# Expert weights laid on the partitions in runs of 8192 bytes

### What does this kernel compute?

```python
def grouped_moe(x, router_w, router_b, w_gate, w_up, w_down):   # x (256, 1024)
    scores = sigmoid(x @ router_w)                              # (256, 16)
    biased = scores + router_b                                  # 4 groups of 4 experts
    expert = top 2 experts of the best group, gate = their scores, normalised to a sum of 1
    for e in range(16):
        xr = rows of x whose token chose e
        hdn = silu(xr @ w_gate[e]) * (xr @ w_up[e])             # (rows, 512)
        y[rows] += gate * (hdn @ w_down[e])                     # w_gate, w_up 1024 x 512, w_down 512 x 1024
```

### Which lines change?

Before, partition p of a buffer held the weight rows p, p + 128, p + 256, ..., each row a run of its own: 2048 bytes for gate and up, 4096 bytes for down. Now it holds neighbouring rows. In each half of 512 rows of gate or up, partition p has the rows 4p to 4p + 3, one run of 8192 bytes; of down it has two runs of two rows. The order of the buffer becomes gate, then up. Since the sum over channels may be taken in any order, the gather now picks the X columns 4m + c for chunk c, a step of 4 floats, and the turn of H picks every second column. The two lines left out of the diff rename the axes of WGU[1] where it is used as flat spare memory.

```diff
--- before.py
+++ after.py
@@ -98,7 +98,7 @@
         self.X = sb("X", [P, NT, D])
         self.XT = sb("XT", [P, NC, SEQ])
         self.LN = sb("LN", [P, 2 * D])
-        self.WGU = [sb(f"WGU{b}", [P, NC, 2, FF]) for b in range(2)]
+        self.WGU = [sb(f"WGU{b}", [P, 2, NC, FF]) for b in range(2)]
         self.WD = [sb(f"WD{b}", [P, NF, D]) for b in range(2)]
         self.M = sb("M", [P, 16384])
         self.SC = sb("SC", [P, 2656])
@@ -187,8 +187,9 @@
 
     rows = slice(half * NC // 2, (half + 1) * NC // 2)
     for j, name in enumerate(("moe_w_gate", "moe_w_up")):
-        w = k.ins[name].rearrange("l e a b -> (l e) a b")[bass.ds(layer * NE + e, 1)].rearrange("o (k p) n -> p (o k) n", p=P)
-        eng.dma_start(to[:, rows, j, :], w[:, rows, :]).then_inc(loaded[half].h, 16)
+        w = k.ins[name].rearrange("l e a b -> (l e) a b")[bass.ds(layer * NE + e, 1), half * HALF:(half + 1) * HALF, :]
+        eng.dma_start(to[:, j, rows, :].rearrange("p q n -> p (q n)"), w.rearrange("o (p q) n -> p (o q n)", p=P)) \
+           .then_inc(loaded[half].h, 16)
 
 
 def load_gate_up(k, eng, layer, e, to, loaded):
@@ -199,12 +200,13 @@
 def load_down(k, eng, layer, e, to, loaded):
 
     w = k.ins["moe_w_down"].rearrange("l e a b -> (l e) a b")[bass.ds(layer * NE + e, 1)]
-    eng.dma_start(to[:, :, :], w.rearrange("o (k p) n -> p (o k) n", p=P)).then_inc(loaded.h, 16)
+    w = w.rearrange("o (c r) n -> (o c) r n", c=2).rearrange("c (p q) n -> p c (q n)", q=2)
+    eng.dma_start(to[:, :, :].rearrange("p (c q) n -> p c (q n)", c=2), w).then_inc(loaded.h, 16)
 
 
 def third_buffers(k):
 
-    return (k.M[:, 0:8192].rearrange("p (c j n) -> p c j n", c=NC, j=2),
+    return (k.M[:, 0:8192].rearrange("p (j c n) -> p j c n", c=NC, j=2),
             [k.M[:, 8192 + 4096 * b:12288 + 4096 * b].rearrange("p (f n) -> p f n", f=NF) for b in range(2)])
 
 
@@ -525,8 +527,8 @@
             pe.wait_ge(self.xg_ready.h, self.xg_ready.at(2 * n + 1))
         for c in range(4):
             for t in range(NT):
-                ch = (4 * half + c) * P
-                last = k.nc.tensor.matmul(k.bank[4][:, c * P:(c + 1) * P], k.X[:, t, ch:ch + P], T["sel"][:, t, :],
+                channels = k.X[:, t, half * HALF:(half + 1) * HALF].rearrange("p (m q) -> p q m", q=4)[:, c, :]
+                last = k.nc.tensor.matmul(k.bank[4][:, c * P:(c + 1) * P], channels, T["sel"][:, t, :],
                                           start=(t == 0), stop=(t == NT - 1))
         last.then_inc(self.gathered.h, 1)
 
@@ -542,7 +544,7 @@
                 pe.wait_ge(half.h, half.at(count))
             for c in range(2):
                 last = k.nc.tensor.matmul(k.bank[6][64 * c:64 * c + 64, :], self.T["XG"][:, kk, 64 * b:64 * b + 64],
-                                          weights[:, kk, :, 256 * c:256 * c + 256], start=(kk == 0), stop=(kk == NC - 1),
+                                          weights[:, :, kk, 256 * c:256 * c + 256], start=(kk == 0), stop=(kk == NC - 1),
                                           skip_group_check=True)
             if kk == NC // 2 - 1:
                 last.then_inc(self.up_half[b].h, 1)
@@ -555,7 +557,7 @@
         if b == 1:
             pe.wait_ge(self.selT_ready.h, self.selT_ready.at(n + 1))
         for j in range(2):
-            last = k.nc.tensor.transpose(k.bank[5][:, 256 + j * P:256 + (j + 1) * P], T["H"][:, j * P:(j + 1) * P], k.ident)
+            last = k.nc.tensor.transpose(k.bank[5][:, 256 + j * P:256 + (j + 1) * P], T["H"].rearrange("p (m q) -> p q m", q=2)[:, j, :], k.ident)
         if b == 0:
             for t in range(NT):
                 last = k.nc.tensor.transpose(k.bank[5][:, t * P:(t + 1) * P], T["gsel"][:, t, :], k.ident)
```

More of the change, by code:

```diff
@@ L963, in attention @@
     dram = k.ins["bias_table"]
-    spare = k.WGU[1].rearrange("p c j n -> p (c j n)")
+    spare = k.WGU[1].rearrange("p j c n -> p (j c n)")
     BIAS = spare[:, 0:AH * SPAN]
@@ L1229, in gdn_tiles @@
     r["WH"] = [M[:, 3072 * x:3072 * x + 3072].rearrange("p (c j n) -> p c j n", c=NC, j=3) for x in range(2)]
-    r["WZ"] = k.WGU[1].rearrange("p c j n -> p (c j n)").rearrange("p (c n) -> p c n", c=NC)
+    r["WZ"] = k.WGU[1].rearrange("p j c n -> p (j c n)").rearrange("p (c n) -> p c n", c=NC)
     r["Z"] = M[:, 6144:8192].rearrange("p (t n) -> p t n", t=NT)
```

### What does the profiler show before the change?

The page is one execution under the profiler, slowest core; times in us unless marked ns, Lnnn a source line. Parts: engine busy times, 40 slices in busy tenths (PEclk is TensorE's granted clock), DMA queues, the critical chain, the costliest instruction groups (busy, mean ns, idle before and its releaser), DMA issues. The chain is left out here.

```text
span 2101.5 us, 25948 instructions
## 1 busy us (share of the span) xinstructions
PE 1924.8 (92%) x10195; PEld 1190.7 (57%) x10195; DVE 640.7 (30%) x1728; ACT 381.8 (18%) x947; POOL 16.4 (1%) x20
## 2 busy tenths in 40 slices
PE   6999988899997989999989899998899988999995
PEld 5899986444343744444336444335899987444432
DVE  0755652311112252111122311112655552211112
ACT  1332231201001231101010210102321332110110
POOL 0000000000000000000000000000000000000000
PEclk9999999999999999999999999999999998999998
DMA  6411412678994816879987678994501303487995
GB/s 168 147 31 30 161 51 91 258 293 325 395 394 196 300 45 236 311 270 394 394 339 260 254 292 327 393 394 135 170 11 50 140 21 139 186 327 268 394 394 192
DMA packets 239646, 482.04 MB, mean 229 GB/s; under 512 B 11689, under 2 KB 64537, under 8 KB 239562
## 3 DMA queue, kind: packets, MB, share of 16 engines
q1 hardware_dynamic: 239562, 480.88, 62.5%
HBM read 479.77 MB, written 1.08 MB: 229 GB/s over the span
## 5 line engine op out<-in xcount | busy, mean ns | idle before, releaser
L544 PE MATMUL bank<-WGU,SC 128*64 128x512 f32 x1920 | 427.5, 595 | 39.7 <-DMA WGU<-moe_w_up 37.0
L544 PEld LDWEIGHTS bank<-WGU,SC 128*64 128x64 f32 x1920 | 133.1, 137 | 305.4 <-issue 247.8
L574 PE MATMUL bank<-WD,SC 128*64 128x512 f32 x896 | 204.4, 598 | 4.9 <-DVE XT L626 4.9
L1398 PE MATMUL bank<-XT,M 128*128 128x256 f32 x768 | 184.0, 394 | 25.8 <-ACT WD L1653 10.0
L1398 PEld LDWEIGHTS bank<-XT,M 128*128 128x128 f32 x768 | 148.8, 199 | 48.6 <-issue 25.8
L626 DVE COPY XT<-bank 64x512 f32<-64x512 f32 x128 | 88.1, 689 | 280.9 <-PE bank L574 280.0
L620 DVE TENSOR_TENSOR SC<-SC,bank 128x256 f32<-128x256 f32 x64 | 26.9, 421 | 476.5 <-ACT SC L597 476.5
L529 PEld LDWEIGHTS bank<-SC,X 128*128 128x128 f32 x1024 | 119.2, 192 | 35.3 <-issue 22.7
L529 PE MATMUL bank<-SC,X 128*128 128x128 f32 x1024 | 128.5, 279 | 8.5 <-DVE SC L615 5.8
L585 PE MATMUL bank<-XT,SC 128*128 128x512 f32 x256 | 118.4, 605 | 5.9 <-DVE XT L626 5.9
L597 ACT ACTIVATE SC<-bank 128x256 f32<-128x256 f32 x64 | 24.6, 384 | 545.6 <-PE bank L544 545.6
(11 more groups left out here) (244 smaller groups left out, 1991.8 us busy)
## 6 DMA issues: line engine op xcount, KB each, us to landing
WGU<-moe_w_gate SPq DMA_DIRECT2D x120, 1024.0 KB, 14.0
WGU<-moe_w_up SPq DMA_DIRECT2D x120, 1024.0 KB, 14.0
WD<-moe_w_down SPq DMA_DIRECT2D x56, 2048.0 KB, 12.8
M<-a_w_in SPq DMA_DIRECT2D x48, 512.0 KB, 5.9
M<-moe_w_down SPq DMA_DIRECT2D x8, 2048.0 KB, 18.9
WGU<-a_w_in SPq DMA_DIRECT2D x2, 4096.0 KB, 15.8
M<-moe_w_gate SPq DMA_DIRECT2D x8, 1024.0 KB, 10.3
M<-moe_w_up SPq DMA_DIRECT2D x8, 1024.0 KB, 12.8
```

What stands on the lines that cost most here:

```text
L544: last = k.nc.tensor.matmul(k.bank[6][64 * c:64 * c + 64, :], self.T["XG"][:, kk, 64 * b:64 * b + 64], weights[:, kk, :, 256 * c:256 * c + ...
L574: last = k.nc.tensor.matmul(k.bank[7][64 * c:64 * c + 64, :], self.T["HT"][:, f % 2, f // 2, :], weights[:, f, 512 * c:512 * c + 512], sta ...
L1398: last = k.nc.tensor.matmul(out, T["WH"][x][:, c, part, :], k.XT[:, c, :], start=(c == 0), stop=(c == NC - 1))
```

### How fast was the old version?

| what | value |
| --- | --- |
| median of the timed runs | 2104.09 us |
| span of the profiled execution | 2101.5 us |
| TensorE matmul busy | 1924.8 us (92%) |
| TensorE weight load busy (overlaps matmul) | 1190.7 us (57%) |
| VectorE, ScalarE busy | 640.7 us (30%), 381.8 us (18%) |
| HBM read | 479.77 MB, 229 GB/s over the span |
| gate/up matmuls (L544), busy | 427.5 us |
| down matmuls (L574), busy | 204.4 us |
| gather (L529), matmul and weight load busy | 128.5 us, 119.2 us |
| gate, up, down loads, from issue to landing | 14.0, 14.0, 12.8 us |

### What was predicted before the run?

The prediction took DMA weight loads at 394 GB/s to bound some 14.5 of 32 pairs; it counted 34 of 39 us as gain and nothing for the gather: 2,104 - 34 = 2,070 us, range 2,058 to 2,160.

### What happened to the run time?

The edit cost 3.7% of the run time.

The changed kernel takes 2185.12 us (median of 4 runs, 2180.95 to 2187.55) against 2106.02 us before in the same comparison: a ratio of 1.037, 95% interval 1.0339 to 1.04. It is slower by some 79 us.

The account below looks back on a forecast made before the run.

Parts of the forecast that it names:

- loads at the old pace: Gather on TensorE: weight loads with the 16-byte step cost nothing extra, giving 2,070 us; held likeliest, faster at 0.58.
- the other case: Gather: loads with a 16-byte step take twice as long, kernel near 2,172 us; nearly as likely, slower at 0.36.
- The other side: Gather: doubled load time adds some 1.7 us to each of 64 gathers, a pair reaches 32.7 us, kernel near 2,172 us.
- the same count of pairs: Expert stage: some 14.5 of the 32 pairs are bound by DMA, the other 17.5 are not.
- its own terms, 0.7 and 3.4 us: Expert stage, if gather loads double: the 14.5 bound pairs lose 0.7 us each, the other 17.5 lose 3.4 us.
- The gain of 34 us: Expert stage weight loads: larger packets at 415 to 425 GB/s save 34 us of 14.5 x 2.67 = 39 us.
- the waits, 39 us: TensorE in bound pairs: 14.5 pairs at 31.93 us instead of 29.26 us, 14.5 x 2.67 = 39 us.
- The turn of H: Two transposes per expert, with 8 bytes between columns: claimed to hardly count; no time given.

### Why was the prediction wrong?

- The main cause of the loss is the gather of the token rows. Its stationary operand (what TensorE loads as weights), 128 columns of X, is read with a step of 16 bytes, and 16 such weight loads then take 3.81 us in place of 1.86 us. There are 64 gathers, all on TensorE's own path, which makes 125 us. With the gather's columns put back alone the kernel took 2063.89 us; with that step alone added to the kernel before it took 2189.58 us, against 2185.12 us for the whole change. (In both the channels no longer match the weight rows, so the values differ while the work is the same.)

- The step that failed is the one that took "loads at the old pace" as the likeliest case: the forecast of 2,070 us put the gather's slower loads at nothing, and they measured 64 x 1.95 = 125 us; 2185.12 us was measured, outside the range of 2,058 to 2,160 us. The prediction said that no row shows a load with that step, and that the loads run as densely as the matmuls. That was the warning: where a weight load already sets the spacing (116 ns apart, matmuls as dense), nothing hides a longer one. The open question should have widened the range up to the other case's own time and past it; the range ended below it.

- The other side was named rightly and priced somewhat low. The prediction gave 1.7 us more per gather and 2,172 us, if a load with that step takes twice as long; measured were 1.95 us more and 2185 us. Twice 1.86 us would have been 1.86 us more and not 1.7 us; with that, and the same count of pairs, its sum comes to 2104 + 14.5 x 1.05 + 17.5 x 3.72 = 2184 us. With its own terms, 0.7 and 3.4 us, it comes to 2174 us, not 2172. The loads went from 116 ns to 238 ns apart, a factor of 2.05. A pair took 33.2 us in place of the 32.7 us that it gave.

- What bounds the kernel was read rightly. In the later pairs the DMA was the limit at 394 GB/s and 31.93 us per pair. With the new weight layout alone it moved 422 GB/s (415 to 425 was the estimate), a bound pair took 29.80 us (estimated 29.6 to 30.3), and the kernel took 2068.04 us, ratio 0.9792 with an interval of 0.9749 to 0.9836. The gain of 34 us that the prediction counted was measured as 42 us (the kernel before took 2109.70 us beside it), 35 to 53 us by the interval. Between the two profiled executions it is 2101.5 - 2065.5 = 36.0 us, of which 34.3 us are waits for gate and up weights that fell from 37.0 to 2.7 us.

- But that gain was only to be had while the DMA was the limit. A pair of 33.2 us on TensorE is longer than the 31.93 us that the old packets needed, so the waits would have gone with or without larger packets. Gain and loss are not two independent terms: the slower gather first uses up the waits, 39 us, and only the rest shows, 64 x 1.95 - 39 = 86 us, against 84.2 us between the spans. The prediction's sum for the other side did count it so, with bound pairs that lose only the rest.

- The turn of H, read with a step of 8 bytes, was held to hardly count. That holds for the time: a pair without waits took 29.33 us with the step and 29.26 us without it, some 2 us in 32 pairs, and the kernel took 2063.89 and 2068.04 us, with overlapping intervals. But its mean load grew from 141 to 202 ns; it is cheap because a turn has only two such loads, not because the step is free.

- The Trainium skill, in "SBUF — State Buffer" under Door 1 (the DMA port swizzle), says that SBUF is read in lines of 16 bytes and that at least two accesses per line are needed for full bandwidth. The traces of the gather agree: two floats out of each 16 bytes cost 5% (1.96 against 1.86 us for 16 loads), one float a factor of 2.05. Those of the turn don't: there two floats out of each 16 bytes already take two loads from 0.20 to 0.32 us. The same passage calls a stride of 4 fp32 free; measured on weight loads, that stride is the one that doubles them, and the measurement decides.

- The Trainium skill, in "DMA: Bandwidth & Descriptors", section "Why small descriptors are slow (HBM only)", names a fixed overhead for each packet on trn2. The trace agrees in kind: a bound pair with 5,120 packets keeps 16 DMA engines busy for 16 x 31.93 = 510.9 us, one with 1,536 packets for 16 x 29.80 = 476.8 us, which makes 34.1 us / 3,584 = 9.5 ns per packet. That is an estimate, and it puts the whole gain down to the number of packets: the order in which the weight rows are read changed with it, and no run varied the two apart.

### What carries over to other kernels?

A data layout is paid for on both sides. Before larger DMA runs are bought with a stepped read, look at who reads: in the gather a stationary operand in float32 that took two floats out of every 16 bytes was nearly free, one that took a single float doubled the loads, and where the weight loads are as dense as the matmuls behind them, any excess goes straight onto the path. Then ask what the new limit is: here the step alone made the pair longer than the old loads, so the faster loads were worth nothing. Two neighbouring weight rows per run would need only a step of 2 in the gather; a kernel with that layout was not tried, since the step of 2 was run with the packets of 8 KB.

### What did the runs show of the hardware?

The time of a float32 weight load with 128 columns follows the 16-byte pieces that it touches, once they are the limit, at 3.81 us / (16 x 128) = 1.86 ns each. In the gather, with one run each for steps 3 and 8:

| step in floats | pieces of 16 bytes per load | 16 loads by that rate | measured |
| --- | --- | --- | --- |
| 1 | 32 | 0.95 us | 1.86 us |
| 2 | 64 | 1.90 us | 1.96 us |
| 3 | 96 | 2.86 us | 2.87 us |
| 4 | 128 | rate taken from here | 3.81 us |
| 8 | 128 | 3.81 us | 3.88 us |

At step 1 something else sets the pace (116 ns per load); the two limits meet close to step 2. The turn of H, which is a transpose, doesn't have that floor: of its two loads in a row the second ends 0.20 - 0.14 = 0.06 us after the first at step 1 and 0.32 - 0.20 = 0.12 us at step 2 (the mean load takes 0.141 and 0.202 us), where the rate gives 32 x 1.86 ns = 0.06 us and 64 x 1.86 ns = 0.12 us. So there a step of 8 bytes already doubles the spacing. The rate doesn't depend on what the DMA writes meanwhile: 3.81 us came out with packets of 2 and 4 KB and with packets of 8 KB. The other surprise was how far runs of 8 KB still help over 2 and 4 KB, 394 to 422 GB/s.
